# Product-key routing: POOL's operations cut into shorter ones, candidate sums on POOL, the choice a head later

**Trace summary.** One profiled execution on the slowest core, in us unless ns is written; L12 is line 12 of the kernel. 1 busy time (PEld: TensorE's weight loads), 2 busy tenths in 40 slices (PEclk: granted clock), 3 DMA queues, 4 the chain that ended last, 5 costly groups with the idle time before them and its releaser, 6 DMA issues.

```text
span 2628.7 us, 38583 instructions
## 1 busy us (share of the span) xinstructions
PE 2434.1 (93%) x14986; PEld 2173.5 (83%) x14986; DVE 2071.9 (79%) x3559; ACT 1156.0 (44%) x1942; POOL 837.9 (32%) x567
## 2 busy tenths in 40 slices
PE   6889999998999978998995897999999999999997
PEld 5778888897778867998995886888888888888886
DVE  3767777733777674545899987999999999999999
ACT  4335565634656654325554772333333333333332
POOL 0000000003555450101565773434344343443430
PEclk9999999999999998999998998999999999999998
DMA  8421122235455455334453589999999999999996
GB/s 309 179 103 69 69 89 69 89 131 180 143 181 164 138 144 175 147 137 138 130 152 88 183 249 413 418 415 419 412 419 417 417 408 415 404 413 417 412 409 246
DMA packets 178823, 651.00 MB, mean 248 GB/s; under 512 B 15728, under 2 KB 84432, under 8 KB 117200
## 3 DMA queue, kind: packets, MB, share of 16 engines
q1 hardware_dynamic: 125680, 341.24, 35.1%
q0 software_dynamic: 38016, 276.84, 26.4%
q10 hardware_dynamic: 14944, 30.44, 4.3%
HBM read 588.62 MB, written 59.72 MB: 247 GB/s over the span
## 4 chain that ended last, share of the span: by engine, by line
PE 71%; DVE 17%; DMA 5%; issue 3%; ACT 3%; POOL 0%; SPq 0%; DVEq 0%; ACTq 0%; PEldq 0%; PEld 0%; POOLq 0%
PE c_pp L910 9%; PE p_py L2720 5%; PE p_py L2722 5%; PE p_py L2721 5%; PE p_pa L2703 5%; PE p_pa L2705 4%; PE p_pa L2704 4%; PE o_ps L1717 4%; PE e_ps L2520 4%; PE s_pg L1434 3%; PE p_py L2734 3%; DMA w_raw<-in_w_stream 2%; PE g_ps L1118 2%; PE a_ps L858 2%; DVE p_uv L2841 2%
## 5 line engine op out<-in xcount | busy, mean ns | idle before, releaser
L2685 POOL DMA_INDIRECT p_uv<-in_uv_rows,merged x256 | 399.5, 1560 | 617.7 <-DVE merged L2858 555.7
L2703 PE MATMUL p_pa<-h2D,w_hi 128*128 128x384 f32 x896 | 318.8, 356 | 20.3 <-DVE w_lo L2812 20.3
L2858 DVE SCALAR_TENSOR_TENSOR merged<-p_uv,p_sw,merged 128x1024 f32<-128x1024 f32 x256 | 328.6, 1283 | 7.1
L2841 DVE CUSTOM_DVE_ANT_0 p_uv<-p_uv,merged 128x1024 f32<-128x1024 f32 x256 | 307.8, 1218 | 11.3 <-DMA p_uv<-in_uv_rows,merged 11.2
L2704 PE MATMUL p_pa<-h2D,w_hi 128*128 128x384 f32 x896 | 302.6, 338 | 0.0
L2705 PE MATMUL p_pa<-h2D,w_lo 128*128 128x384 f32 x896 | 302.6, 338 | 0.0
L2754 ACT ACTIVATE w_hi<-w_raw 128x2048 fp32r<-128x2048 f32 x110 | 210.4, 1912 | 148.9 <-PE p_py L2722 81.3
L2812 DVE TENSOR_TENSOR w_lo<-w_raw,w_hi 128x2048 fp32r<-128x2048 f32 x110 | 251.6, 2288 | 24.6 <-ACT w_hi L2754 24.5
L2720 PE MATMUL p_py<-w_hi,p_wh 128*128 128x512 f32 x672 | 265.5, 395 | 1.8 <-DVE w_lo L2812 1.8
L2722 PE MATMUL p_py<-w_hi,p_wl 128*128 128x512 f32 x672 | 265.3, 395 | 0.0
L2721 PE MATMUL p_py<-w_lo,p_wh 128*128 128x512 f32 x672 | 265.1, 394 | 0.0
(11 more groups left out here) (421 smaller groups left out, 6006.8 us busy)
## 6 DMA issues: line engine op xcount, KB each, us to landing
w_raw<-in_w_stream SPq DMA_DIRECT2D x174, 1024.0 KB
g_pairs<-e_st SPq DMA_DIRECT2D x5, 4096.0 KB, 16.9
p_g<-g_pairs SPq DMA_DIRECT2D x64, 320.0 KB
s_sums<-sum_rows ACTq DMA_DIRECT2D x38, 512.0 KB, 5.0
t_ada<-in_w_ada SPq DMA_DIRECT2D x16, 1024.0 KB
xc_dram<-c_xc SPq DMA_DIRECT2D x8, 1284.0 KB, 5.4
w_lo<-in_w_stream POOLq DMA_DIRECT2D x8, 1024.0 KB, 10.9
p_ve<-in_v_early SPq DMA_DIRECT2D x8, 1024.0 KB, 13.4
```

The source lines that it names most:

```text
L2685: nc.gpsimd.indirect_dma_start(uv[:, k % RING, :], None, K.uv_rows, bass.IndirectOffsetOnAxis(K.sidx[:, t, c:c + 1], 0)).then_inc(K.gather ...
L2703: nc.tensor.matmul(ps_a[m][:, :], wh[:, k, cols], K.h2D[0][:, k, :], start=k == 0, stop=False)
L2841: nc.vector.tensor_tensor_reduce(uv[:, b, 0:D], uv[:, b, 0:D], K.hrow[:, t, :], 1.0, 0.0, ALU.mult, ALU.add, sa[:, at:at + 1]).then_inc(do ...
L2858: nc.vector.scalar_tensor_tensor(ys[:, t, :], uv[:, b, D:2 * D], sw[:, at:at + 1], ys[:, t, :], ALU.mult, ALU.add).then_inc(v_done, 1)
```

**Old kernel.**

| what | before |
|---|---|
| time, median of 3 runs | 2633.75 us (2630.75 to 2636.99) |
| the profiled execution | 2630.48 us |
| its span | 2628.7 us |
| TensorE (PE) busy | 2434.1 us, 93% |
| VectorE (DVE) busy | 2071.9 us, 79% |
| ScalarE (ACT) busy | 1156.0 us, 44% |
| GpSimd (POOL) busy | 837.9 us, 32% |

**Reference program.**

```python
q = (xi @ w_pq).reshape(TOK_BLOCK, PEER_HEADS, 2, PEER_DQ // 2)
s = jnp.einsum('thcd,hckd->thck', q, sub_keys).astype(jnp.float32)
top_s, top_i = lax.top_k(s, PEER_TOPK)
cand_s = (top_s[:, :, 0, :, None] + top_s[:, :, 1, None, :]).reshape(TOK_BLOCK, PEER_HEADS, -1)
cand_i = (top_i[:, :, 0, :, None] * N_KEYS + top_i[:, :, 1, None, :]).reshape(TOK_BLOCK, PEER_HEADS, -1)
best_s, pos = lax.top_k(cand_s, PEER_TOPK)
idx = jnp.take_along_axis(cand_i, pos, axis=-1)
gate = jax.nn.softmax(best_s, axis=-1).astype(xi.dtype)
```

**Patch.** POOL's product and sums of the look-up, and its early subtractions, are cut into shorter instructions over the same elements. For heads 1 to 6 POOL adds the candidates; VectorE adds them for heads 0 and 7. VectorE makes the choice of head h-1 behind the search of head h, except that the choices of heads 5 and 6 both stand ahead of the search of head 7. ScalarE's exponential of head h-2 goes behind the replicas of head h-1. The best values, candidates, masks and replicas get a second buffer (the masks' and replicas' second ones in the space of h32).

```diff
+    def candidates(engine, h):
+        v16, cand = v16s[h % 2], cands[h % 2]
+        for at, a0, na, nb in BLOCKS:
+            ins = engine.tensor_tensor(cand[:, :, at:at + na * nb].rearrange("p t (a b) -> p t a b", a=na),
+                                       v16[:, :, 0, a0:a0 + na].unsqueeze(3).to_broadcast([P, NT, na, nb]),
+                                       v16[:, :, 1, 0:nb].unsqueeze(2).to_broadcast([P, NT, na, nb]), ALU.add)
+        ins.then_inc(cand_done, 1)
...
-            nc.gpsimd.tensor_tensor(ul[m], ur[m][:, :, :], uh[m].bitcast(F32), ALU.subtract).then_inc(ul_done, 1)
+            for k in range(0, KD, 2):
+                ins = nc.gpsimd.tensor_tensor(ul[m][:, k:k + 2, :], ur[m][:, k:k + 2, :], uh[m][:, k:k + 2, :].bitcast(F32), ALU.subtract)
+            ins.then_inc(ul_done, 1)
...
-        lows(0)
-        for h in range(LOOKED_UP):
-            lows(h + 1)
+        def pairs_added(h):
+            pool.wait_ge(top_done, h + 1)
+            if h >= 2:
+                pool.wait_ge(sub_done, h - 1)
+            candidates(nc.gpsimd, h)
+
+        def look_up(h):
+            eq, fr = eqs[h % 2], frs[h % 2]
             pool.wait_ge(x_eq, 2 * h + 2)
             pool.wait_ge(fr_done, 2 * h + 2)
             found = eq[:, :, :, :, :].rearrange("p c t e k -> p (c t) (e k)")
-            nc.gpsimd.tensor_tensor(found, found, fr[:, :, :, :, :].rearrange("p c t e k -> p (c t) (e k)"), ALU.mult).then_inc(x_mul, 1)
+            copies = fr[:, :, :, :, :].rearrange("p c t e k -> p (c t) (e k)")
+            for r in range(2 * NT):
+                ins = nc.gpsimd.tensor_tensor(found[:, r, :], found[:, r, :], copies[:, r, :], ALU.mult)
+            ins.then_inc(x_mul, 1)
             pool.wait_ge(x_mul, h + 1)
-            for i, n in enumerate((8 * TOPK, 4 * TOPK, 2 * TOPK)):
-                nc.gpsimd.tensor_tensor(found[:, :, 0:n], found[:, :, 0:n], found[:, :, n:2 * n], ALU.add).then_inc(x_sum, 1)
+            for i, (n, rows) in enumerate(((8 * TOPK, 2), (4 * TOPK, 5), (2 * TOPK, 10))):
+                for r in range(0, 2 * NT, rows):
+                    part = found[:, r:r + rows, :]
+                    ins = nc.gpsimd.tensor_tensor(part[:, :, 0:n], part[:, :, 0:n], part[:, :, n:2 * n], ALU.add)
+                ins.then_inc(x_sum, 1)
                 pool.wait_ge(x_sum, 3 * h + i + 1)
...
+        lows(0)
+        lows(1)
+        look_up(0)
+        for h in range(1, LOOKED_UP):
+            pairs_added(h)
+            lows(h + 1)
+            if h > 1:
+                look_up(h - 1)
+        look_up(LOOKED_UP - 1)
...
@@ scalar, in the loop over heads, behind the replicas of head h-1
-                gate_exp(h - 1)
+            if h == 1:
+                gate_exp(0)
+            if h >= 3:
+                gate_exp(h - 2)
+        gate_exp(PH - 2)
...
         def search(h, s):
             dve.wait_ge(sc_done, 3 * h + 3)
-            top16([(sc[s][:, t, c, :], v16[:, t, c, :], i16[:, t, c, :]) for t in range(NT) for c in range(2)])
...
+            top16([(sc[s][:, t, c, :], v16[:, t, c, :], i16[:, t, c, :]) for t in range(NT) for c in range(2)], top_done)
+            dve.wait_ge(top_done, h + 1)
+            if h:
+                dve.wait_ge(fr_done, 2 * h)
+            nc.vector.tensor_copy(f16[:, :, :, :], i16[:, :, :, :]).then_inc(f_done, 1)
+
+        def choose(h):
+            cand, eq = cands[h % 2], eqs[h % 2]
             if h:
                 weights(h - 1)
...
+            dve.wait_ge(cand_done, h + 1)
             top16([(cand[:, t], bv[:, t, :], ki[:, 2, t, :]) for t in range(NT)])
...
-        for h in range(PH):
+        search(0, 0)
+        candidates(nc.vector, 0)
+        choose(0)
+        search(1, 1)
+        for h in range(2, PH - 1):
             search(h, h % 2)
+            choose(h - 1)
+        choose(PH - 2)
+        search(PH - 1, (PH - 1) % 2)
+        candidates(nc.vector, PH - 1)
+        choose(PH - 1)
         look_up(PH - 1)
         weights(PH - 1)
+        dve.wait_ge(x_done, LOOKED_UP)
```

More of the change, by code:

```diff
@@ L2075, in phase_route @@
     sc = [sb(f"r_sc{i}", [P, NT, 2, NKEYS]) for i in range(2)]
-    v16 = sb("r_v16", [P, NT, 2, TOPK]); i16 = sb("r_i16", [P, NT, 2, TOPK], U32); f16 = sb("r_f16", [P, NT, 2, TOPK], BF16)
+    v16s = [sb(f"r_v16{i}", [P, NT, 2, TOPK]) for i in range(2)]; i16 = sb("r_i16", [P, NT, 2, TOPK], U32); f16 = sb("r_f16", [P, NT, 2, TOPK], BF16)
     NC = 64
-    cand = sb("r_cand", [P, NT, NC])
+    cands = [sb(f"r_cand{i}", [P, NT, NC]) for i in range(2)]; cand_done = sem("r_cand_done")
     bv = sb("r_bv", [P, NT, TOPK])
@@ L2083, in phase_route @@
     name = sb("r_name", [P, 2, TOPK]); names = sb("r_names", [P, 2, TOPK, TOPK], BF16)
-    eq = sb("r_eq", [P, 2, NT, TOPK, TOPK], BF16)
-    fr = sb("r_fr", [P, 2, NT, TOPK, TOPK], BF16); f_done = sem("r_f_done"); fr_done = sem("r_fr_done"); bs = sb("r_bs", [P, NT, TOPK]); be = sb("r_be", [P, NT, TOPK])
+    spare = K.h32[:, :, :].rearrange("p k t -> p (k t)")
+    pairs = 2 * NT * TOPK * TOPK // 2
+    in_spare = lambda i: spare[:, i * pairs:(i + 1) * pairs].bitcast(BF16).rearrange("p (c t e k) -> p c t e k", c=2, t=NT, e=TOPK)
+    eqs = [sb("r_eq", [P, 2, NT, TOPK, TOPK], BF16)[:, :, :, :, :], in_spare(0)]
+    frs = [sb("r_fr", [P, 2, NT, TOPK, TOPK], BF16)[:, :, :, :, :], in_spare(1)]; f_done = sem("r_f_done"); fr_done = sem("r_fr_done"); bs = sb("r_bs", [P, NT, TOPK]); be = sb("r_be", [P, NT, TOPK])
     sm = sb("r_sm", [P, NT])
@@ L2272, in replicas @@
             act.wait_ge(f_done, h + 1)
-            if h:
-                act.wait_ge(x_mul, h)
+            if h >= 2:
+                act.wait_ge(x_mul, h - 1)
+            fr = frs[h % 2]
             for c in range(2):
@@ L2341, in stage, with top16 @@
             dve.wait_ge(chain, done[0])
-        def top16(rows):
+        def top16(rows, found=None):
             stage(nc.vector.max(best[:, 0:8], values) for values, best, _ in rows)
@@ L2349, in top16 @@
             stage(nc.vector.max(best[:, 8:16], values) for values, best, _ in rows)
-            stage(nc.vector.max_index(index[:, 8:16], best[:, 8:16], values) for values, best, index in rows)
+            last = [nc.vector.max_index(index[:, 8:16], best[:, 8:16], values) for values, best, index in rows]
+            if found is None:
+                stage(last)
+            else:
+                last[-1].then_inc(found, 1)
         def search(h, s):
             dve.wait_ge(sc_done, 3 * h + 3)
-            top16([(sc[s][:, t, c, :], v16[:, t, c, :], i16[:, t, c, :]) for t in range(NT) for c in range(2)])
[L2355 to L2359, removed]
+            v16 = v16s[s]
+            top16([(sc[s][:, t, c, :], v16[:, t, c, :], i16[:, t, c, :]) for t in range(NT) for c in range(2)], top_done)
[5 more added lines that the diff above has]
+            cand, eq = cands[h % 2], eqs[h % 2]
             if h:
                 weights(h - 1)
-                dve.wait_ge(fr_done, 2 * h)
-            nc.vector.tensor_copy(f16[:, :, :, :], i16[:, :, :, :]).then_inc(f_done, 1)
-            dve.wait_ge(top_done, h + 1)
+            dve.wait_ge(cand_done, h + 1)
             top16([(cand[:, t], bv[:, t, :], ki[:, 2, t, :]) for t in range(NT)])
@@ L2382, in search @@
                 dve.wait_ge(named, 1)
-            if h:
-                dve.wait_ge(x_done, h)
+            if h >= 2:
+                dve.wait_ge(x_done, h - 1)
             for c in range(2):
```

**Effect.** Slower: a run takes 0.51% more time than it did.

The time rose from 2633.46 us (median of 5 runs) to 2648.56 us (median of 5 runs, 2643.61 to 2649.57); the ratio of after to before is 1.0051, with a 95% interval of 1.004 to 1.0062.

The account below looks back on a forecast made before the run. TensorE was taken to set the pace; choice 6 beginning 11.0 us later, plus up to 1 us for head 7's candidates, made the end 11 to 12 us later: 2645 us predicted, range 2639 to 2649.

Parts of the forecast that it names:

- TensorE sets the pace: Between two heads TensorE is busy 24.00 of 24.00 us; taking 2 us a head off VectorE mostly makes it wait for scores.
- The order at the end: Before search 7, VectorE waits some 9 us for ScalarE's late exponential; choice 6's maxima begin 11.0 us later, near 1422.2 us.
- The same 8.73 us for choice 6: Behind its later start, choice 6 was to take 8.73 us, as before, ahead of head 7's search of 12.27 us.
- The up to 1 us that was added for the last head's candidates meeting POOL: Ahead of the transposes, head 7's candidates now meet POOL's look-up, adding up to 1 us.
- The rival, a gain through the vanished collision: Exponential early enough, head 1's 8.00 us collision gone, VectorE's 7 us lag behind scores disappears: 2627 us; faster given 5%.

**Why the prediction was right in its number, and where its reason failed.**

**The main cause.** The kernel became slower because the new order puts VectorE's choices (the 16 best of a head's candidate sums, with weights and masks) beside POOL's look-ups (the product of masks and replicas and its sums) and what follows them, which hold up VectorE's small operations, and because two choices now stand ahead of the last search, the second of them (choice 6) behind an exponential that ScalarE issues late. With the look-up's product and sums taken out and that exponential moved forward, the transposes that end the stage came 11.20 us sooner than in the changed kernel, out of the 14.70 us that it had lost there. The other 3.50 us stayed with the new order: the last search begins that much later, with a choice more ahead of it (1.3 us of them still a wait for the exponential, 0.7 us a choice 6 that took 9.41 us in place of 8.73 us).

**TensorE sets the pace: right for TensorE, not for VectorE.** The forecast was that VectorE, freed of the candidates' sums, would mostly wait for scores. TensorE was busy for 24.00 of 24.00 us in the stretch between two heads both before and after, and the score copies of head 6 and the exponential stood where they had stood, within 0.3 us, counted from the stage's start. But of the searches from head 2 on, VectorE waited for scores only ahead of those of heads 2 and 3 (11.33 and 3.09 us); from the choice of head 2 on it was late by its own work, and search 6 began 4.59 us behind its scores. POOL was busy for 20.07 us of a period of 24.66 us, as forecast (20 to 22 us).

**The order at the end: right in place and size, wrong in the reason.** The forecast let the maxima of choice 6 begin 11.0 us later than before; they began 11.61 us later. But the step behind it, that VectorE would be done with choice 5 at about 1412 us and then wait some 9 us for the exponential, failed. VectorE ended choice 5 at 1421.05 us (in a stage that began 1.67 us later than before) and waited 2.12 us: it began the search of head 6 only 4.59 us after the scores were there, and choice 5 took 11.46 us. The forecast had taken every choice for 8.7 us, as in the kernel before, where the look-up lay beside the search. Beside the look-up and the operations behind it, choices 2 to 6 took 11.5 to 12.8 us. That the start of choice 6 came out right is partly luck: the exponential still came last, but by 2.12 us only, and some 2 us more of lateness would have moved the start. The lateness and the wait lay over each other: moving the exponential alone gained 0.54 us at the transposes (the whole kernel then took 2647.68 us against 2648.56 us), taking out the look-up alone 3.40 us, and then the forecast wait appeared, with 9.97 us. Both together gained 11.20 us.

**The same 8.73 us for choice 6: wrong in size.** It took 11.52 us, for the same reason. These 2.79 us are most of why the stage lost 14.70 us where 11 to 12 us had been forecast, and why the time came out at 2648.56 us, close to the upper end of the range, instead of 2645 us. The up to 1 us that was added for the last head's candidates meeting POOL wasn't needed: they took 0.61 us, since POOL's last look-up ended at 1448.69 us, just ahead of them.

**The rival, a gain through the vanished collision: did not come.** The forecast named one way to a shorter time: the 8.00 us that four sums of candidates had stood against POOL's long operations in head 1 vanish, and with them VectorE's lag. These 8.00 us were gone from VectorE. But shorter operations alone, in the old order, left the time where it was (ratio to before 0.9999, 0.9989 to 1.0008): the collision shrank to 2.56 us, and the look-up, which lasts 12.7 us in pieces instead of 10.8 us, reached into the choices. And the new order with the long operations put back cost as much (ratio 1.0053) as with the short ones (1.0051). So neither length of the look-up's operations decides; what lies beside the look-up does.

Which operations are held up can be read from the runs. With POOL's product put back as one operation of 5.08 us, a two-input product of VectorE that takes 0.24 us alone took 3.64 us and ended with it, while the reduction and the reciprocal just ahead of it kept 0.24 and 0.19 us. Beside POOL's pieces of some 0.64 us (6.35 us for ten), VectorE's casts, tensor_scalar and two-input operations of 0.2 to 0.3 us became as long as a piece or somewhat longer, though not each of them: of the twelve small operations of choice 4, six took 0.67 to 0.83 us. The page "SBUF — State Buffer" of the Trainium skill, section "Who interferes with whom", says that a VectorE instruction with two inputs in SBUF contends with a GpSimd instruction that reads SBUF, that a copy, cast or tensor_scalar can contend when it runs in a two-port mode, where whichever engine issues first holds the shared pair of ports for its whole instruction, and that one with at most one input outside those modes does not contend. The traces agree with that, in the numbers just given; which mode an instruction ran in they don't show.

What stays open: whether the candidates' sums on POOL cost or gain anything by themselves was not tried apart from the order. Nor were the early subtractions told apart from the look-up: in choice 5 they held up VectorE as the look-up did, they were in short pieces in every run of the new order, and taking the look-up out also moved most of them out of the choices.

**What to carry to other kernels.**

When work moves to a helper engine or a step is held back, look at what will then run beside what: an operation's time before holds only for the neighbour it had there. Where two reasons hold up the same point, taking away one shows little (0.54 and 3.40 us here, 11.20 us for both), so test them together before one is called harmless. And in a pipeline paced by another engine, a step that is held back can be paid for at the end, where the last two stand in a row (3.50 us here).

**What the runs showed of the hardware.**

The operations of VectorE that POOL holds up and those that it doesn't are told apart clearly: the maxima, their indices and the replacements kept their times beside the look-up (ten MAX8 took 2.03 us with POOL busy and idle), while about half of the small two-input operations, casts and tensor_scalar rose from about 0.2 to 0.7 or 0.8 us. Cutting an operation of POOL into ten raised its time from 5.09 to 6.35 us, some 0.14 us a piece.
